# A hybrid encoder layer on 8 cores: first-supertile weights converted straight into the weight ring and stored from it

## The chip, the cores and the metric

The kernel runs as one program on the 8 cores of one Trainium2 chip. Each core has five engines with their own instruction streams: TensorE (PE; its weight loads are PEld), VectorE (DVE), ScalarE (ACT), GpSimd (POOL) and SyncE (SP), and 16 DMA engines, fed by queues: q1 holds what SP issues, q10 what ScalarE issues, q0 what GpSimd issues (a transfer that converts the type is issued by GpSimd in this kernel). The metric is device time in microseconds of the slowest core.

## The reference

The layer gets 16 prompt sequences of 2048 rows and 2 long sequences of 8192 rows, 16 meta rows ahead of each, and computes for every sequence, with weights in f32 on input:

```
z = rms_norm(h, norm_g) @ w_in                 # q | k | v | u | g
a = window_attention(rope(q), rope(k), v, sink) @ w_attn_out
f = fourier_mix(u) @ w_fourier                 # real part of a 2-D FFT over rows and 128 channels
gates = sigmoid(g + b_gate)
h = h + (gates[:D] * a + gates[D:] * f) @ w_out
h = h + square(relu(rms_norm(h, norm_mlp_g) @ w_up)) @ w_down
y = rms_norm(h, norm_final_g), meta rows dropped
```

D is 1024, the hidden width of the last part 4096, attention has 8 query heads and 2 key heads in a band of three 128-row blocks.

## The kernel before, in words

Each core owns two prompt sequences and a quarter (2048 rows) of a long one, 6144 rows in all, cut into 12 supertiles of 512 rows. The program has two blocks, with every engine joining at the end of the first.

**Block 1.** Tile stage: 17 tiles of 128 rows (meta rows and the first prompt sequence) are normed, transposed and projected to q, k, v and u; the results go to DRAM scratch (xnT_scr, qT_scr, kT_scr, V_scr, u_p). In tiles 4 to 11 GpSimd also folds the Fourier weights (`fold`, `folded`, lines 1353 to 1369: load two f32 tiles, add and subtract, store into waf_bf). Then comes the list `front`: the Fourier transform of that sequence in 24 A steps (TensorE over u, result ya stored into y_p), then 35 B steps in 7 groups (loads yb from y_p, a result in `frame`), with the 13 attention steps of supertile 0 between them, 7 after the A steps and one after each of the first six B groups. GpSimd stores the finished frame with 6 transfers into fT_scr; SP waits for them (line 1310) at the end of its block. ya has three buffers, so an A step of a fourth group waits for the first group's store; yb has two, so each group's y_p is loaded when the group two before it is done.

**Weights.** Matmuls use bf16. `pool_cast` (line 1010) issues from GpSimd's queue a DMA from the f32 weight in DRAM to a bf16 copy in DRAM: 8 gate chunks, 4 attention-output halves, 4 output, 16 up and 16 down chunks. One is issued after each tile from the second on (16 in the tile stage), 16 more beside the `front` steps, the last 16 in supertile 0. A chunk is 128 x 2048 bf16 elements, 512 KB, and is loaded by `load_chunk` (line 1044) from SP's queue into a ring of 7 buffers; it waits for the cast group of four (S_cast) in supertile 0, and for the last use of the chunk 7 places back. A supertile uses 48 chunks: 8 g with 4 af between them, 4 out, 16 up, 16 dn. The first 7 are loaded in block 1.

**Block 2**, for each supertile: gates (line 1459), attention and Fourier products (lines 1470, 1475), merge on DVE and POOL (lines 1694, 1728), output projection (1484, 1493), second norm and transposes (1428), up projection (1444, 1510) with the next supertile's attention mixed in (`mixes`; scores 1154, sink and value products 1162, 1176, 1183; masks on POOL at 1241; reciprocal of the denominators on DVE at 1225), squared relu (1651, 1711), down projection (1523) with tiles of later sequences mixed in. GpSimd's instructions stand in that order too: the merge of each of 8 column groups c, then the masks. SP issues 12 chunks, then the next q, k, V and Fourier loads, then 20 chunks with the first x loads of the next tiles among them, then the rest one by one.

Of the kernel before, what the change touches and what calls it, by code (L numbers as in the profile page):

```python
# [21 lines left out]
NA_P, NB_P, NBO_P = 86, 24, 24  # L22
# [147 lines left out]
def build_program():  # L170
# [13 lines left out]
    w_g = din("w_g", [8, 128, 2048])  # L184
# [143 lines left out]
    def sig(name, step=1):  # L328
        return Sig(nc, es, name, step)
# [5 lines left out]
    S_cast = [sig("cast%d" % i) for i in range(12)]  # L335
# [12 lines left out]
    S_xh, S_yo = slots("xh_in", 4), slots("y_out", 4)  # L348
    S_xnl, S_fl, S_ql = sig("xnT_in", 16), sig("fT_in", 16), sig("qkv_in", 16)
    S_ring, S_dnu = slots("ring", RING), sig("dn_used")  # L350
    S_ssq2, S_sq2, S_rs2, S_xn2 = [sig(n) for n in ("ssq2", "sq2", "rs2", "xn2")]
    S_mask, S_pv, S_rcp, S_den = [sig(n) for n in ("mask", "pv", "rcp", "den")]
    S_merge, S_sqr, S_fin = [sig(n) for n in ("merge", "sqr", "fin")]
# [656 lines left out]

    def pool_cast(e, k):

        def cast(dst, src, g):
            e.dma_start(out=dst.rearrange("p (a b) -> p a b", b=1024),
                        in_=src.rearrange("p (a b) -> p a b", b=1024)).then_inc(S_cast[g].sem, 16)
        if k < 8:
            cast(wg_bf[k], w_g[k], k // 4)
        elif k < 12:
            e.dma_start(out=waf_bf[k - 8, :, 0:1024], in_=w_ao[k - 8, :, :]).then_inc(S_cast[2].sem, 16)
        elif k < 16:  # L1020
            cast(wout_bf[k - 12], w_out[k - 12], 3)
        elif k < 32:
            cast(wup_bf[k - 16], w_up[k - 16], k // 4)
        else:
            cast(wdn_bf[k - 32], w_dn[k - 32], k // 4)

    chunks, chunk_no = [], {}
    for st in range(12):
# [7 lines left out]

    def chunk_src(n):
        kind, st, k = chunks[n]
        return {"g": (wg_bf, 0), "af": (waf_bf, 8), "out": (wout_bf, 12), "up": (wup_bf, 16), "dn": (wdn_bf, 32)}[kind] + (k,)

    def load_chunk(e, n):

        kind, st, k = chunks[n]
        src, first, k = chunk_src(n)
        if st == 0:
            g = (first + k) // 4
            e.wait_ge(S_cast[g].sem, 16 * 4)
            if g == 2:
                e.wait_ge(S_wfs.sem, S_wfs.after(3))
        if n >= RING:  # L1050
            pk, ps_, pi = chunks[n - RING]
            if pk == "g":
                filled(e, ("gf", ps_, pi))
            elif pk == "af":
                filled(e, ("f", ps_, 2 * pi + 1))
            elif pk == "out":
                filled(e, ("o", ps_, 3, 1))
            elif pk == "up":
                filled(e, ("up", ps_, 2 * pi + 1))
            elif pi % 8 == 7:  # L1060
                filled(e, ("dn", ps_, pi // 8, 3))
            else:
                e.wait_ge(S_dnu.sem, S_dnu.after(ps_ * 14 + pi // 8 * 7 + pi % 8))
        e.dma_start(out=ring[n % RING][:, :], in_=src[k, :, :]).then_inc(S_ring[n % RING].sem, 16)

    NS = 12

# [181 lines left out]
    with nc.Block() as block:  # L1249
# [21 lines left out]
        @block.sync  # L1271
        def _(e):
            e.dma_start(out=csf[:], in_=c_cs[:, :]).then_inc(S_wul.sem, 16)
            for g in range(4):
                e.dma_start(out=wut[:, g, :], in_=w_ut[g * 128:(g + 1) * 128, :]).then_inc(S_wul.sem, 16)
            e.dma_start(out=g1b[:], in_=g1[0:1, :].partition_broadcast(128)).then_inc(S_g1.sem, 16)
            for i in range(3):
                sp_x(e, i)
            e.wait_ge(S_tabz.sem, S_tabz.after(0))
            for i in range(2):  # L1280
                sp_tables(e, i)
            e.dma_start(out=bg[:], in_=b_gate[:, :]).then_inc(S_csp.sem, 16)
            e.dma_start(out=own[:], in_=c_own[:, :]).then_inc(S_csp.sem, 16)
            e.dma_start(out=g2b[:], in_=g2[0:1, :].partition_broadcast(128)).then_inc(S_csp.sem, 16)
            e.dma_start(out=g3b[:], in_=g3[0:1, :].partition_broadcast(128)).then_inc(S_csp.sem, 16)
            e.dma_start(out=sinke[0:64, :], in_=sinkd[0:1, 4:8].partition_broadcast(64)).then_inc(S_sink.sem, 16)
            e.dma_start(out=sinke[64:128, :], in_=sinkd[0:1, 0:4].partition_broadcast(64)).then_inc(S_sink.sem, 16)
            for (kind, x, m) in tile_slots(*segs[0])[1:]:
                sp_slot(e, kind, x, m)
            stores_done(e, segs[0][1])  # L1290
            for j in range(len(F0.ucs)):
                sp_uc(e, F0, j)
            e.wait_ge(S_wfs.sem, S_wfs.after(3))
            e.dma_start(out=qT[:, :, :], in_=qT_scr[0:4, :, :].rearrange("t p c -> p t c")).then_inc(S_ql.sem, 16)
            e.dma_start(out=kT[:, 0:640], in_=kT_scr[0, :, 0:640]).then_inc(S_ql.sem, 16)
            e.dma_start(out=Vp[:, 0:5, :], in_=V_scr[0, 0:5, :, :].rearrange("k p c -> p k c")).then_inc(S_ql.sem, 16)
            for m in range(F0.last("A") + 6):
                sp_fourier(e, F0, m)
            e.dma_start(out=xnT[:].rearrange("p t a b -> p t (a b)"), in_=xnT_scr[0:4, :, :].rearrange("t p c -> p t c")
                        ).then_inc(S_xnl.sem, 16)  # L1300
            for n in range(RING):
                load_chunk(e, n)
                if n < 4:
                    for m in range(F0.last("A") + 6 + 5 * n, F0.last("A") + 11 + 5 * n):
                        sp_fourier(e, F0, m)
            for m in range(F0.last("A") + 26, len(F0.steps)):
                sp_fourier(e, F0, m)
# [44 lines left out]
        def _(e):  # L1352
# [35 lines left out]
            for (kind, x, m) in tile_slots(*segs[0])[1:]:  # L1388
                pool_slot(e, kind, x, m)
                if kind == "U":  # L1390
                    if 4 <= x < 12:
                        (folded if x % 2 else fold)((x - 4) // 2)
                    if x >= 1:
                        pool_cast(e, late)
                        late += 1
            stores_done(e, segs[0][1])
            e.dma_start(out=F0.tb[0:2 * NB_P].rearrange("p a b c d -> p (a b c d)"), in_=c_tb_p[:, :]
                        ).then_inc(F0.S_tb.sem, 16)
            for (kind, x, m) in front:
                if kind == "att":  # L1400
                    pool_attention(e, 0, x, m)
                else:
                    pool_fourier(e, F0, m)
                    if m % (3 if m < NB_P else 4) == 0 and late < 32:
# [3 lines left out]
            assert late == 32  # L1408

    with nc.Block() as block:  # L1410

        @block.tensor
        def _(e):
# [2 lines left out]
                return ring[chunk_no[(kind, st, k)] % RING][:, at:at + n]  # L1416

            def landed(kind, st, k):
                n = chunk_no[(kind, st, k)]
                e.wait_ge(S_ring[n % RING].sem, S_ring[n % RING].after(n // RING))  # L1420

            def transposed(st, t):
                e.wait_ge(S_xn2.sem, S_xn2.after(st * 4 + t))
# [110 lines left out]
        def _(e):  # L1534
# [189 lines left out]
        def _(e):  # L1724
            for st in range(NS):
                for c in range(8):
                    freed(e, ("f", st, c))
                    e.tensor_tensor(out=mT[:, c, :], in0=tmps[(2 * c) % 4][:, :], in1=tmps[(2 * c + 1) % 4][:, :],  # L1728
                                    op=ALU.add).then_inc(S_merge.sem, 1)
                    if st == 0 and c % 2 == 1:  # L1730
                        pool_cast(e, 32 + c // 2)
                if st == 0:
                    for k in range(2):
                        filled(e, ("o", 0, 1 + k, 1))
                        pool_cast(e, 36 + k)
                for (what, f) in mixes[st]:
                    if what != "U":
                        pool_attention(e, st + 1, what, f)
                    elif st == 0 and f % 3 == 2:
                        filled(e, ("up", 0, f))  # L1740
                        pool_cast(e, 38 + f // 3)
# [64 lines left out]
```

## Time and profile before

| what | us |
|---|---|
| median of 3 runs (lowest, highest) | 3206.01 (2985.97, 3285.67) |
| the profiled execution, its own time | 2999.59 |
| its span, slowest core | 2998.1 |
| TensorE busy in it | 2710.9 (90%) |
| VectorE, ScalarE, GpSimd busy | 1364.7, 1079.0, 604.0 |

TensorE is busy nine tenths of the span, but not evenly: in the page's 40 slices its busy share begins with 5644588 and stays at 9 or 8 from there on, while the DMA row begins with 8997698. All stretches below are counted from the start of the span. Supertile 0 begins at 341.89 us, its down projection at 484.43.

### The profile page before, as it was taken

The page shows a single profiled execution, that of the slowest core. Times are in us where ns is not written, and L with a number is a line of the kernel's source. Part 1 is how long each engine was busy: PE and PEld are TensorE (multiplying, and loading weights), DVE is VectorE, ACT ScalarE, POOL GpSimd, SP SyncE. Part 2 cuts the span into 40 slices and gives each one's busy share as a digit, 9 for nine tenths or more (in the row PEclk, how much of TensorE's full clock was granted, in tenths as well). Part 3 has the DMA queues.
Part 4 walks back from the last instruction along what each step waited for, and adds up shares of the span by engine and source line. Part 5 has one row for each costly group of instructions (what it writes and reads, how often), then busy time and mean ns, then how long its engine had stood idle before and what let it go on. Part 6 is the DMA issues. An engine that isn't in the chain of part 4 may idle for free.

```text
span 2998.1 us, 50350 instructions; the slowest of 8 cores (2959.1 to 2998.1 us)
## 1 busy us (share of the span) xinstructions
PE 2710.9 (90%) x16357; PEld 1339.9 (45%) x16357; DVE 1364.7 (46%) x1902; ACT 1079.0 (36%) x2108; POOL 604.0 (20%) x712
## 2 busy tenths in 40 slices
PE   5644588999999999999999999999889999999998
PEld 4421244544554544443554444444334444444453
DVE  3323245456446436346554634634524625345241
ACT  3322134444444334134454433424313424143230
POOL 2532222212222112012331211201111202012100
PEclk9875699999999999999999999999999999999997
DMA  8997698664664574665565567475576464464642
GB/s 185 219 170 154 182 200 214 207 226 148 209 230 141 181 244 144 186 217 166 198 230 177 167 189 251 152 269 190 145 150 210 153 206 154 155 225 141 204 150 96
DMA packets 191145, 557.25 MB, mean 186 GB/s; under 512 B 39109, under 2 KB 61501, under 8 KB 189891
## 3 DMA queue, kind: packets, MB, share of 16 engines
q1 hardware_dynamic: 172063, 481.73, 50.5%
q0 software_dynamic: 15664, 60.58, 10.1%
q10 hardware_dynamic: 3168, 11.72, 1.0%
q8 instruction: 143, 2.34, 0.3%
q14 instruction: 107, 0.88, 0.1%
HBM read 501.41 MB, written 105.11 MB: 202 GB/s over the span
## 4 chain that ended last, share of the span: by engine, by line
PE 74%; DMA 7%; DVE 4%; issue 2%; ACT 1%; SPq 0%; DVEq 0%; ACTq 0%; POOLq 0%
PE ps L1523 20%; PE ps L1510 17%; PE ps L1459 10%; PE ps L588 4%; PE ps L1493 4%; PE ps L1470 3%; PE ps L1475 3%; PE ps L595 2%; PE ps L1183 2%; DMA sb<-wup_bf 2%; DMA sb<-y_s 1%; PE ps L1484 1%; PE ps L1444 1%; PE ps L577 1%; PE ps L1154 1%
## 5 line engine op out<-in xcount | busy, mean ns | idle before, releaser
L1523 PE MATMUL ps<-sb,sb 128*128 128x512 bf16 x3072 | 753.0, 388 | 0.2
L1510 PE MATMUL ps<-sb,sb 128*128 128x512 bf16 x2688 | 609.1, 380 | 10.8 <-DMA sb<-wup_bf 10.8
L1523 PEld LDWEIGHTS ps<-sb,sb 128*128 128x128 bf16 x3072 | 293.4, 99 | 329.4 <-issue 54.7
L1510 PEld LDWEIGHTS ps<-sb,sb 128*128 128x128 bf16 x2688 | 260.9, 98 | 326.5 <-issue 18.8
L1711 DVE TENSOR_TENSOR sb<-sb 128x512 bf16<-128x512 f32 x384 | 266.0, 716 | 282.2 <-ACT sb L1651 279.1
L1651 ACT ACTIVATE sb<-ps 128x512 f32<-128x512 f32 x384 | 225.4, 598 | 402.7 <-PE ps L1510 365.2
L1459 PE MATMUL ps<-sb,sb 128*128 128x512 bf16 x1536 | 351.3, 382 | 17.8 <-PEq L1249 17.8
L1241 POOL TENSOR_TENSOR sb<-sb,sb 128x512 bf16<-128x512 bf16 x184 | 210.7, 1164 | 644.8 <-ACT sb L1192 644.8
L1694 DVE TENSOR_TENSOR sb<-ps,sb 128x512 f32<-128x512 f32 x192 | 131.5, 690 | 335.7 <-PE ps L1470 316.4
L1728 POOL TENSOR_TENSOR mT<-sb,sb 128x512 bf16<-128x512 f32 x96 | 121.3, 1264 | 777.9 <-DVE sb L1694 777.9
L1685 DVE TENSOR_TENSOR sb<-ps,sb 128x512 f32<-128x512 f32 x192 | 130.9, 688 | 306.3 <-PE ps L1523 258.4
L1459 PEld LDWEIGHTS ps<-sb,sb 128*128 128x128 bf16 x1536 | 151.3, 99 | 203.0 <-issue 25.9
L1632 ACT ACTIVATE sb<-ps,sb 128x512 f32<-128x512 f32 x192 | 129.7, 687 | 304.1 <-PE ps L1459 302.5
L588 PE MATMUL ps<-sb,sb 128*128 128x512 bf16 (+1 forms) x784 | 193.7, 392 | 2.0 <-DVE sb L904 1.8
L1225 DVE RECIPROCAL sb<-sb 128x512 f32<-128x512 f32 x48 | 160.9, 3353 | 5.0
L1192 ACT ACTIVATE sb<-ps 128x512 bf16<-128x512 f32 x280 | 151.7, 599 | 7.5 <-PE ps L1154 7.3
L1610 ACT ACTIVATE xn<-sb 128x1024 bf16<-128x1024 f32 x48 | 50.1, 1044 | 276.9 <-DVE sb L1685 276.9
L798 ACT ACTIVATE sb<-ps 128x512 bf16<-128x512 f32 (+1 forms) x98 | 58.5, 597 | 224.7 <-PE ps L588 212.8
L854 DVE SCALAR_TENSOR_TENSOR sb<-sb,sb,sb 128x1024 bf16<-128x1024 f32 (+1 forms) x99 | 133.5, 1349 | 10.3
L1493 PE MATMUL ps<-sb,mT 128*128 128x512 bf16 x576 | 130.2, 379 | 0.0
L588 PEld LDWEIGHTS ps<-sb,sb 128*128 128x128 bf16 (+1 forms) x784 | 76.5, 100 | 100.3 <-issue 19.3
L1470 PE MATMUL ps<-sb,sb 128*128 128x512 bf16 x384 | 101.6, 388 | 14.2 <-DMA sb<-fT_scr 7.7
(133 smaller groups left out, 2767.6 us busy)
## 6 DMA issues: line engine op xcount, KB each, us to landing
sb<-wup_bf SPq DMA_DIRECT2D x192, 512.0 KB, 4.1
sb<-wdn_bf SPq DMA_DIRECT2D x192, 512.0 KB, 3.7
sb<-wg_bf SPq DMA_DIRECT2D x96, 512.0 KB, 5.8
sb<-xsr SPq DMA_DIRECT2D x81, 512.0 KB, 5.5
sb<-xp SPq DMA_DIRECT2D x64, 512.0 KB, 6.6
sb<-waf_bf SPq DMA_DIRECT2D x48, 512.0 KB, 6.8
sb<-wout_bf SPq DMA_DIRECT2D x48, 512.0 KB, 4.9
yp<-sb SPq DMA_DIRECT2D x32, 512.0 KB, 4.2
```

The costliest lines, as they stand in the source:

```text
L588: ins = e.matmul(b.tile[0:nu, :], lhsT=xt[:, kt, 0:nu], rhs=Wu[:, kt, :], start=(kt == 0), stop=(kt == 7))
L854: e.scalar_tensor_tensor(out=xns[i % 3][0:n, :], in0=xst[i % 4][0:n, :], scalar=stat(i, 2)[0:n, :], in1=g1b[0:n, :], op0=ALU.mult, op1=ALU ...
L1192: e.activation(out=pts[(2 * j + h) % 4][:, :], in_=b.tile[:, :], func=AF.Exp, scale=0.125).then_inc(b.free, 1)
L1225: e.reciprocal(out=t1[:, :], in_=t1[:, :]).then_inc(S_rcp.sem, 1)
L1241: e.tensor_tensor(out=p_, in0=p_, in1=mk, op=ALU.mult).then_inc(S_mask.sem, 1)
L1459: ins = e.matmul(b.tile[:, :], lhsT=chunk("g", st, c, kt * 256 + off, 128), rhs=xnT[:, :, kt, :], start=(kt == 0), stop=(kt == 7))
L1470: ins = e.matmul(b.tile[:, :], lhsT=chunk("af", st, c // 2, (c % 2) * 512 + g * 128, 128), rhs=aT[:, g, :], start=(g == 0), stop=(g == 3))
L1493: ins = e.matmul(b.tile[:, :], lhsT=mT[:, c, t * 128:(t + 1) * 128], rhs=chunk("out", st, c // 2, (c % 2) * 1024 + hf * 512, 512), start=( ...
L1510: ins = e.matmul(b.tile[:, :], lhsT=chunk("up", st, f // 2, kt * 256 + (f % 2) * 128, 128), rhs=xnT[:, :, kt, :], start=(kt == 0), stop=(k ...
L1523: ins = e.matmul(b.tile[:, :], lhsT=actT[:, i * 4 + f, t * 128:(t + 1) * 128], rhs=chunk("dn", st, hf * 8 + i, f * 512, 512), start=(i == ...
L1651: e.activation(out=relus[f % 4][:, :], in_=b.tile[:, :], func=AF.Relu).then_inc(b.free, 1)
L1711: e.tensor_tensor(out=actT[:, f, :], in0=relus[f % 4][:, :], in1=relus[f % 4][:, :], op=ALU.mult).then_inc(S_sqr.sem, 1)
```

## The change

Ring chunks of kinds g, out and up of supertile 0 are no longer cast into DRAM and then loaded. GpSimd issues one converting DMA from the f32 weight into the ring buffer (`pool_direct`, new); SP waits until it has landed and stores the buffer into the bf16 copy in DRAM, from which supertiles 1 to 11 load as before. TensorE waits for the landing in the ring (S_dir), not for the store. A buffer is reused when it has been used and, for such a chunk, stored (S_keep). The attention-output, Fourier and down weights keep the old way. Casts are in another order and at other places: attention output at tiles 2 to 5, three down chunks at tiles 7, 9, 11, the direct loads of the first five g chunks at tiles 12 to 16, nine down chunks beside `front`, the last four in supertile 0's up projection; the other 23 direct loads follow the use of the chunk 7 places back. Two more edits: five of the 13 attention steps of supertile 0 stand ahead of the A steps, four after them, two among the B steps, two behind them, with the q, k, V loads for them moved into the tile stage; and the wait for the 6 stores of fT moves from the end of SP's first block to the load of fT in the second.

```
         if k < 4:
             e.dma_start(out=waf_bf[k, :, 0:1024], in_=w_ao[k, :, :]).then_inc(S_cast[0].sem, 16)
         else:
             e.dma_start(out=wdn_bf[k - 4].rearrange("p (a b) -> p a b", b=1024),
                         in_=w_dn[k - 4].rearrange("p (a b) -> p a b", b=1024)).then_inc(S_cast[k // 4].sem, 16)
...
+    direct = [n for n in range(48) if chunks[n][0] in ("g", "out", "up")]
+    def slot_free(e, n):
         if n >= RING:
             pk, ps_, pi = chunks[n - RING]
+            if n - RING in kept:
+                chunk_kept(e, n - RING)
...
+    def load_chunk(e, n):
+        kind, st, k = chunks[n]
+        dst, k = chunk_src(n)
+        if n in kept:
+            chunk_landed(e, n)
+            e.dma_start(out=dst[k, :, :], in_=ring[n % RING][:, :]).then_inc(S_keep[n % RING].sem, 16)
+            return
...
+    def pool_direct(e, n):
+        kind, st, k = chunks[n]
+        src = {"g": w_g, "out": w_out, "up": w_up}[kind]
+        slot_free(e, n)
+        e.dma_start(out=ring[n % RING][:, :].rearrange("p (a b) -> p a b", b=1024),
+                    in_=src[k].rearrange("p (a b) -> p a b", b=1024)).then_inc(S_dir[n % RING].sem, 16)
+    def pool_directs(e, kind, k):
+        for n in direct:
+            if n >= RING and chunks[n - RING][0] == kind and chunks[n - RING][2] == k:
+                pool_direct(e, n)
...
-    front = F0.of("A") + first_mix[:7]
+    front = first_mix[:5] + F0.of("A") + first_mix[5:9]
     for k, s in enumerate(F0.of("B")):
         front.append(s)
-        if k % 5 == 4 and k // 5 < 6:
-            front.append(first_mix[7 + k // 5])
+        if k in (9, 14):
+            front.append(first_mix[9 if k == 9 else 10])
+    front += first_mix[11:]
...
+            for m in range(len(F0.steps)):
                 sp_fourier(e, F0, m)
+                if m in (0, 4, 8, 12, 16, 18, 20):
+                    load_chunk(e, nxt)
+                    nxt += 1
...
-            e.wait_ge(S_fo[0].sem, 16 * 6)
...
-                    if kind == "U": ... if x >= 1: pool_cast(e, late)
+                    if 2 <= x < 6 or x in (7, 9, 11):
                         pool_cast(e, late)
+                    if x in (12, 13, 14, 15, 16):
+                        pool_direct(e, direct[x - 12])
...
-                if st == 4:
-                    e.wait_ge(S_fo[1].sem, 16 * 6)
+                if st in (0, 4):
+                    e.wait_ge(S_fo[st // 4].sem, 16 * 6)
...
+                    if st == 0:
+                        pool_directs(e, "g", c)
+                        if c % 2 == 1:
+                            pool_directs(e, "af", c // 2)
                 if st == 0:
+                    for k in range(4):
+                        pool_directs(e, "out", k)
                 for (what, f) in mixes[st]:
                     if what != "U":
                         pool_attention(e, st + 1, what, f)
+                    elif st == 0 and f % 2 == 1:
+                        pool_directs(e, "up", f // 2)
+                        if f in (7, 13, 19, 25):
+                            pool_cast(e, 16 + (f - 7) // 6)
```

## Rows read from the trace of the kernel before

**Rows 1.** Busy time by stretch: stretch, length, engines, clock, DMA share, GB/s.

```profile
core 5: us, PE busy (x) PEld busy (x) DVE busy (x) ACT busy (x) POOL busy (x), PEclk, DMA share, GB/s
...
60.00:182.00 122.00, 88.54 (x951) 63.79 (x947) 51.36 (x95) 46.51 (x124) 75.73 (x106) 0.90 0.96 209
...
202.00:246.00 44.00, 13.29 (x28) 3.34 (x26) 7.90 (x12) 7.12 (x12) 3.91 (x8) 0.50 0.90 154
246.00:262.00 16.00, 12.00 (x34) 2.56 (x30) 9.54 (x9) 7.17 (x13) 8.98 (x8) 0.61 0.59 147
262.00:325.00 63.00, 22.11 (x242) 11.62 (x242) 23.76 (x30) 14.35 (x28) 10.87 (x14) 0.50 0.90 183
...
342.00:400.00 58.00, 58.00 (x272) 26.24 (x270) 20.07 (x31) 18.85 (x30) 12.95 (x14) 0.96 0.75 172
400.00:485.00 85.00, 72.02 (x401) 33.26 (x400) 45.35 (x54) 34.51 (x64) 24.00 (x29) 0.96 0.96 194
...
620.00:2998.00 2378.00, 2290.75 (x13333) 1108.58 (x13330) 1114.93 (x1524) 870.28 (x1658) 418.59 (x447) 0.98 0.57 184
```

**Rows 2.** Waits (total, times, longest), 0 to 500 us; last row: 60 to 182.

```profile
PE ps L648 <- DMA sb<-y_p: 30.6, 5, 11.8
...
POOL wfo L1365 <- DMA wfab<-w_fb: 24.0, 4, 7.3
...
PE ps L1510 <- DMA sb<-wup_bf: 10.8, 3, 6.4
...
PE ps L613 <- DVE sb L895: 22.2, 14, 7.9
```

**Rows 3.** Waits of SP's own queue, 0 to 500 us.

```profile
SPq L1310 <- DMA fT_scr<-sb: 21.3, 1, 21.3
...
SPq L501 <- DMA y_p<-ya_p: 10.3, 1, 10.3
```

**Rows 4.** DMA queues, 455 to 473 us, last row 1768 to 1785: packets, MB, share.

```profile
q0 software_dynamic: 80, 1.57, 66.6%
q1 hardware_dynamic: 473, 1.56, 34.8%
...
q0 software_dynamic: 96, 1.34, 40.2%
```

**Rows 5.** Landing of ring loads (L1064) and of casts (L1014), to 620 us.

```profile
DMA to landing us min/median/max: 3.2/9.4/30.9
...
DMA to landing us min/median/max: 5.5/11.3/25.0
```

**Rows 6.** The chain that ended last, 0 to 500 us: start, length, what.

```profile
341.89 5.66 PE ps L1459 x16
...
370.00 3.45 PE ps L1459 x16
...
385.54 3.45 PE ps L1484 x16
...
400.33 20.61 DMA sb<-wup_bf
```

**Rows 7.** Instructions of POOL in order of time: start, length, what, idle before.

```profile
152.55 1.27 POOL L1365 TENSOR_TENSOR wfo<-wfab,wfab 128x512 bf16<-128x512 f32 x1 [2.92 <-DMA wfab<-w_fb]
...
355.40 1.26 POOL L1728 TENSOR_TENSOR mT<-sb,sb 128x512 bf16<-128x512 f32 x1 [3.91 <-DVE sb L1694]
...
376.12 1.26 POOL L1728 TENSOR_TENSOR mT<-sb,sb 128x512 bf16<-128x512 f32 x1 [3.91 <-DVE sb L1694]
```

**Rows 8.** Instructions of PE in order of time.

```profile
237.86 1.05 PE L627 MATMUL ps<-uc_p,sb 86*88 86x512 bf16 x2 [25.74 <-ACT ya_p L825]
...
341.89 3.57 PE L1459 MATMUL ps<-sb,sb 128*128 128x512 bf16 x8 [17.84 <-PEq L1249]
...
421.18 3.54 PE L1510 MATMUL ps<-sb,sb 128*128 128x512 bf16 x8 [6.42 <-DMA sb<-wup_bf]
```

**Rows 9.** The page's group of the reciprocal: busy, mean ns.

```profile
L1225 DVE RECIPROCAL sb<-sb 128x512 f32<-128x512 f32 x48 | 160.9, 3353 | 5.0
```

More of the change, by code:

```diff
@@ L334, in build_program @@
     S_cpool, S_csp, S_sink = sig("c_pool"), sig("c_sp"), sig("sink")
-    S_cast = [sig("cast%d" % i) for i in range(12)]
+    S_cast = [sig("cast%d" % i) for i in range(5)]
     S_sexp, S_vz = [sig(n) for n in ("sexp", "vz")]
@@ L350, in build_program @@
     S_ring, S_dnu = slots("ring", RING), sig("dn_used")
+    S_keep, S_dir = slots("kept", RING), slots("direct", RING)
     S_ssq2, S_sq2, S_rs2, S_xn2 = [sig(n) for n in ("ssq2", "sq2", "rs2", "xn2")]
@@ L1038, in chunk_src, with chunk_landed, chunk_kept @@
         kind, st, k = chunks[n]
[L1039 to L1049, printed above, removed]
+        return {"g": wg_bf, "af": waf_bf, "out": wout_bf, "up": wup_bf, "dn": wdn_bf}[kind], k
+    direct = [n for n in range(48) if chunks[n][0] in ("g", "out", "up")]
+    kept = {n: sum(1 for o in direct[:i] if o % RING == n % RING) for i, n in enumerate(direct)}
+    loaded = {n: sum(1 for o in range(n % RING, n, RING) if o not in kept) for n in range(len(chunks)) if n not in kept}
+    def chunk_landed(e, n):
+        s_, m = (S_dir[n % RING], kept[n]) if n in kept else (S_ring[n % RING], loaded[n])
+        e.wait_ge(s_.sem, s_.after(m))
+    def chunk_kept(e, n):
+        e.wait_ge(S_keep[n % RING].sem, S_keep[n % RING].after(kept[n]))
+    def slot_free(e, n):
         if n >= RING:
             pk, ps_, pi = chunks[n - RING]
+            if n - RING in kept:
+                chunk_kept(e, n - RING)
             if pk == "g":
@@ L1063, in load_chunk @@
                 e.wait_ge(S_dnu.sem, S_dnu.after(ps_ * 14 + pi // 8 * 7 + pi % 8))
-        e.dma_start(out=ring[n % RING][:, :], in_=src[k, :, :]).then_inc(S_ring[n % RING].sem, 16)
+    def load_chunk(e, n):
[5 more added lines that the diff above has]
+            return
+        if st == 0 and kind == "af":
+            e.wait_ge(S_cast[0].sem, 16 * 4)
+            e.wait_ge(S_wfs.sem, S_wfs.after(3))
+        elif st == 0:
+            e.wait_ge(S_cast[1 + k // 4].sem, 16 * 4)
+        elif st == 1 and n - 48 in kept:
+            chunk_kept(e, n - 48)
+        slot_free(e, n)
+        e.dma_start(out=ring[n % RING][:, :], in_=dst[k, :, :]).then_inc(S_ring[n % RING].sem, 16)
+    def pool_direct(e, n):
+        kind, st, k = chunks[n]
+        src = {"g": w_g, "out": w_out, "up": w_up}[kind]
+        slot_free(e, n)
+        e.dma_start(out=ring[n % RING][:, :].rearrange("p (a b) -> p a b", b=1024),
[4 more added lines that the diff above has]
+                pool_direct(e, n)
     NS = 12
@@ L1289, in _ @@
                 sp_slot(e, kind, x, m)
+                if (kind, x) == ("P", 14):
+                    e.wait_ge(S_wfs.sem, S_wfs.after(3))
+                    stores_done(e, 7)
+                    e.dma_start(out=qT[:, :, :], in_=qT_scr[0:4, :, :].rearrange("t p c -> p t c")).then_inc(S_ql.sem, 16)
+                    e.dma_start(out=kT[:, 0:640], in_=kT_scr[0, :, 0:640]).then_inc(S_ql.sem, 16)
+                    e.dma_start(out=Vp[:, 0:5, :], in_=V_scr[0, 0:5, :, :].rearrange("k p c -> p k c")
+                                ).then_inc(S_ql.sem, 16)
             stores_done(e, segs[0][1])
@@ L1292, in _ @@
                 sp_uc(e, F0, j)
[L1293 to L1297, printed above, removed]
-                sp_fourier(e, F0, m)
[L1299 to L1307, printed above, removed]
+            nxt = 0
+            for m in range(len(F0.steps)):
+                sp_fourier(e, F0, m)
+                if m in (0, 4, 8, 12, 16, 18, 20):
+                    load_chunk(e, nxt)
+                    nxt += 1
+                if m == F0.last("A"):
+                    e.dma_start(out=xnT[:].rearrange("p t a b -> p t (a b)"),
+                                in_=xnT_scr[0:4, :, :].rearrange("t p c -> p t c")).then_inc(S_xnl.sem, 16)
+            assert nxt == RING
             for t in range(4):
                 e.dma_start(out=xh[:, t, :], in_=x_src(0, t)).then_inc(S_xh[t].sem, 16)
-            e.wait_ge(S_fo[0].sem, 16 * 6)
         @block.scalar
@@ L1403, in _ @@
                     pool_fourier(e, F0, m)
-                    if m % (3 if m < NB_P else 4) == 0 and late < 32:
+                    if (m % 6 == 5 if m < NB_P else m % 5 == 4) and late < 16:
                         filled(e, F0.key(m))
@@ L1407, in _ @@
                         late += 1
-            assert late == 32
+            assert late == 16
     with nc.Block() as block:
```

28 lines of the change are left out of this document (5 added, 23 removed).

## The prediction

> **What bounds the kernel now.** I read the span of the slowest core first, 2998.1 us, then busy time by stretch [rows 1], then waits, then the queues. From 620 us on TensorE is busy 2290.75 of 2378 us and the DMA engines 57%; the change leaves the order of work there alone. What it touches lies before 485 us, where the rows read the other way: from 60 to 182 us the DMA share is 0.96, in 202 to 246 and 262 to 325 it is 0.90 with TensorE busy 13.29 of 44 and 22.11 of 63 us at a granted clock of 0.50 (the 1.2 GHz level). The first block is bound by transfers; supertile 0 (342 to 485) is bound by TensorE, with a DMA share of 0.75 and then 0.96.
>
> The waits say which transfers [rows 2, 3, 8]. In the tile stage the gpsimd queue waits 24.0 us in four waits for the Fourier weights it folds, queued around casts on its own queue. In the Fourier A steps TensorE stands 25.74 us until 237.86 because a store of ya has not left its buffer. Before the B steps SP waits 10.3 us for the last such store. Inside the B steps TensorE waits 30.6 us in 5 waits for y_p. At the block's end SP waits 21.3 us for the fT stores and TensorE 17.84 us for the block to end. In supertile 0 it waits 10.8 us for up-projection chunks.
>
> Why are they late? Compare the two queues in one stretch [rows 4]: from 455 to 473 us the gpsimd queue moved 1.57 MB in 80 packets and 66.6% of 16 engines, so a packet of a cast occupies its engine for at least 0.666 x 18 x 16 / 80 = 2.4 us; the SP queue moved the same volume in 473 packets at 34.8%, 0.21 us each. A 512 KB cast costs 3.99 us of all engines (0.666 x 18 / 1.57 x 0.524), a 512 KB plain move 2.10. The longest landing of a ring load is 30.9 us against a median of 9.4 [rows 5], and the chain stands 20.61 us on one at 400.33 [rows 6]. A ring load is 512 KB in packets of 3.3 KB (1.56 MB in 473), some ten on each engine: 30.9 us is 3.1 for each, so nearly every one waited behind a cast packet. By the Trainium skill (DMA: Bandwidth & Descriptors, Queues, rings and completion order) an engine alternates between the queues that have work and changes over only after a whole packet. By that rule the trace's 30.9 us is explained by packet length, and step 2 below would give 20 us; by volume alone it would give 7.
>
> A cast into SBUF exists at 1768 us: 1.34 MB in 96 packets at 40.2% of 17 us, so 2.67 us for 512 KB and 1.1 us a packet [rows 4]. Rows of 1024 elements can only make its packets smaller. I price a direct conversion at 2.67 us; the upper bound is the cast's 3.99.
>
> **The change, part by part, against this execution's 2999.6 us** (span 2998.1 and 1.5 around it; the three runs shown have a median of 3206.0, 6.9% above it, and a lowest of 2986.0; my sum refers to 2999.6).
>
> Casts. Block 1 issues 28 full casts and 4 halves; after it 12 full ones (w_down), 4 halves and 5 direct loads. Its 7 ring loads become 5 stores and 2 loads, equal volume. Supertile 0 issues 16 casts now; then 4 and 23 direct loads (3 gate, 4 out, 16 up), with 23 loads turned into stores.
>
> 1. Tile stage. Between a fold's loads and its use no full cast stands any more (a half one in the first). The fourth fold, with half casts around it, waited only 2.92 us [rows 7]. 24.0 - 4 x 2.92 = **12 us**, on the path since rope waits behind the fold and TensorE waits 22.2 us for it [rows 2]. Bounds 5 (DMA volume decides) and 20. Full casts fall from 12 to 3, 5 directs and 3.8 us of q/k/V loads (0.94 MB, moved here) come: 0.96 x 122 - 36 + 13 + 4 = 98 us in 110, which fits.
> 2. A steps. 5 casts were issued ahead of the stall, now 2: 12 us less. q/k/V loads gone: 3.8 less. Up to four ring moves added at 2.1: 8.4 more. By volume 7 us; if small packets wait behind whole cast packets, the stall ends when two casts instead of five have drained, up to 20. I take **13**, the middle, as both mechanisms show.
> 3. Store ahead of B. Casts issued just before it fall from 3 to 1, yet three ring moves lie there: of 10.3 us I take **4** (0 to 6).
> 4. B steps. 8 casts become 5 (12 us), 7 ring moves leave (14.7): 26.7 us of transfer in a stretch that waits 30.6. One y_p load still takes its own latency after each step: **18** (8 to 26).
> 5. Block end. SP's wait for the fT stores goes into block 2's fT load, so gate chunk 0 runs early. Late next is the fT load itself, which chunk 0 covered: TensorE comes to its first aT product 5.66 us after 341.89 [rows 6] with no wait, and I take the load to need most of that. **2** (0 to 6). The attention steps moved ahead of A fill TensorE's idle time there; where they stood they were covered by y_p loads. Zero; without that cover they would have cost their 12.00 us of TensorE [rows 1]. The two steps put last lie under the fT store.
> Front sum: 12 + 13 + 4 + 18 + 2 = **49 us** (20 to 78).
>
> 6. Supertile 0, gate and out. gpsimd now issues a chunk when one seven places back is used and stored. Second gate chunk merged at 356.7, so chunk 5 is issued near 357.1 and needed at 370.0: slack 12.9 [rows 6, 7]. Sixth merge ends at 377.4, its second out chunk goes at 377.9 and is needed two chunks into the product that begins at 385.54 (eight in 3.45 us, so 387.3): slack 9.4. The next four go when the out products are done, 400.33 [rows 6], and the first is needed at 421.18 - 6.42 = 414.8: slack 14.4 [rows 8]. With landing time L the stalls add, since gpsimd follows TensorE: L - 12.9, L - 9.4, L - 14.4, each not below zero. At L = 11.3, the casts' median [rows 5], **2 us** lost. Bounds: 0 at the shortest 5.5; 38 at the longest 25.0.
> 7. Up stage. Transfers in 400 to 485: 0.96 x 85 = 82 us now; minus 10 casts (40), plus 13 directs (35) and 4 casts (16): 93 us. In 85 us that is over by 8; against it stand the 10.8 us of waits of ring loads behind 4 us packets, which thin out. I charge **8** (-11 to +20: all waits gone, or directs priced as casts, 17 more). Behind gpsimd's new waits for a chunk's store stand the attention masks, behind SP's waits for landings the q/k/V and first x loads; with 30 us between a chunk's issue and use they are in time.
> 8. SP issues as many transfers as before; its 28 stores wait for a landing where they waited for a group of casts, and supertile 1's loads wait for stores long done. Zero, under cover of the same ring distance.
> Sum: 49 - 2 - 8 = 39: **2960 us**.
>
> **Rivals.**
> - A: forecast, 2960 (own range 2938 to 2985). Chance 0.60.
> - B: packet length is nearly everything. Front at 70, up waits gone (+10): 2999.6 - 80 = 2920; half way, 2930. For it: the stall at 237.86 and the 30.9 us landing. Against: 12 casts into DRAM remain in the block. 0.17.
> - C: what the front wins, supertile 0 gives back. L = 18, from queued directs and stores, costs 17; the up stage 15; front 35: 2997. For it: share 0.96 there and 11 more conversions. 0.15.
> - D: slower. Direct loads land as late as the slowest cast row. L = 25 costs 38, the up stage 11, the front gives only its volume bound 20: 2999.6 - 20 + 49 = 3029. The point: 3L - 36.7 equals front less up stage, L = 25.9 at 49 - 8 and L = 15.2 at 20 - 11. Against it: that landing is at one point of a saturated stretch. 0.04.
> - E: VectorE holds gpsimd's issue. The page's reciprocal lasts 3.35 us [rows 9]; one such hold at each of the three slacks costs 10: 2970. The issues in the rows beside busy VectorE last 0.5 us each, so I give it 0.02. By the Trainium skill (SBUF — State Buffer, SBUF: two separate sides) descriptors written by GpSimd wait while VectorE runs a two-port mode.
> - F: the change does not do what it says to the front: transfers there are bound by volume that merely moves, gain 10: 2990. 0.02.
>
> **Numbers.** A change within 2% (60 us, about what a measurement of this kernel can tell from none) reaches from 2940 to 3060. Below 2940: most of B and a tail of A, 0.19. Above 3060: part of D beyond its price, 0.02. The range 2922 to 2999 leaves out D and the edges of B and C, 2 in 10.
>
> **What would show each step.** Folding waits near 3 us (1). The gap before the eighth A step under 13 us (2). y_p waits near 12 us and B in about 45 us (4). Supertile 0's first gate product 45 us earlier, right after the last attention step, with a gap of some 15 us before its first aT product (5). Direct loads landing near 11 us; gaps before gate chunk 5 and out chunk 2 (6); TensorE waits on direct chunks in the up stage, masks late (7). From supertile 1 on nothing may change. I am wrong if the A gap stays over 20 us, or if gpsimd stands in the wait for a stored chunk while TensorE waits for a mask.

## The result and the profile after

The ratio of the changed kernel's time to that of the kernel before is 0.9917, with a 95% interval of 0.9894 to 0.9940: 0.8% faster, within the 2% band. The profiled execution took 2963.85 us against 2999.59 before. The medians as given, 3044.82 and 3101.91 us, contain executions in which one die ran at a lower clock for a reason that is not the kernel's; the ratio leaves them out. A second measurement beside later experiments gave 0.9922 (0.9907 to 0.9936). The forecast was 2960 with a range of 2922 to 2999, a gain of 39 us, ratio 0.987. The gain is 25 us (0.0083 of 2991): the way was right, the size was not, and the measured median lies outside the stated range. The two profiled executions differ by more, 35.7 us, because core 5 by itself took 2391.2 us from supertile 1 to the end before and 2377.8 after, where the mean over the eight cores did not move (2370.9 and 2371.0). That the one time 2963.85 came within 4 us of the forecast is luck.

Where it came from is best read as stage lengths, in us, means over the eight cores of each profiled execution. All are counted between starts of products on TensorE. "A steps" and "B steps" run from the first to the last start of their line, "A to B" and "B to gate" from that last start to the first start of the next line; the others run from the first start of one line to the first start of the next, beginning at the start of the span and ending at its end.

| kernel | A begins | A steps | A to B | B steps | B to gate | gate to down | down to supertile 1 | supertile 1 to end |
|---|---|---|---|---|---|---|---|---|
| before | 199.2 | 42.1 | 15.4 | 62.0 | 19.0 | 143.7 | 123.1 | 2370.9 |
| changed | 188.9 | 34.7 | 14.2 | 41.2 | 16.6 | 165.3 | 118.5 | 2371.0 |

The first block gained 42 us (337.7 to 295.6), supertile 0 up to its down projection lost 21.6, the down projection gained 4.6, and from supertile 1 on nothing moved. On core 5, the slowest in both, the first and last start of the gate and the down products of supertile 0 in the changed kernel are these; [rows 8] has the gate's start before, 341.89:

```profile
L1495 PE MATMUL ps<-sb,sb x128: 379/379/634, 299.9 to 346.1; 128*128 128x512 bf16 x128
L1559 PE MATMUL ps<-sb,sb x256: 379/379/631, 467.9 to 583.7; 128*128 128x512 bf16 x128
```

The stretches of [rows 1], read again in the changed kernel (stretch, length, busy time of each engine, granted clock, DMA share, GB/s):

```profile
202.00:246.00 44.00, 15.68 (x54) 4.37 (x54) 11.90 (x15) 9.04 (x17) 8.74 (x10) 0.50 0.82 192
...
262.00:325.00 63.00, 35.94 (x252) 17.65 (x252) 16.83 (x23) 13.06 (x21) 13.09 (x16) 0.66 0.54 133
...
342.00:400.00 58.00, 35.12 (x236) 19.07 (x235) 18.93 (x29) 14.83 (x27) 7.30 (x11) 0.82 0.98 226
400.00:485.00 85.00, 75.22 (x384) 33.06 (x383) 49.29 (x56) 37.24 (x72) 25.25 (x31) 0.94 1.01 236
```

Where TensorE had 58.00 busy us of 58 before, it has 35.12, with the DMA share up from 0.75 to 0.98. The saturated stretch has moved from the first block into supertile 0. First the waits that answer to [rows 2, 3] (total, times, longest; 0 to 500 us), then TensorE's own in supertile 0 (280 to 500 us), all on core 5:

```profile
POOL wfo L1400 <- DMA wfab<-w_fb: 17.8, 4, 5.7
...
PE ps L649 <- DMA sb<-y_p: 25.3, 5, 7.7
...
SPq L1042 <- DMA sb<-w_up: 84.6, 15, 13.5
```

```profile
PE ps L1196 <- DMA sb<-V_scr: 18.9, 1, 18.9
PE ps L1559 <- DMA sb<-wdn_bf: 9.8, 1, 9.8
...
PE ps L1520 <- DMA sb<-w_out: 3.2, 1, 3.2
PE ps L1506 <- DMA sb<-waf_bf: 2.6, 1, 2.6
```

The folds and y_p wait less. The waits of the up products for ring chunks (10.8 us before) are gone. In their place TensorE stands 18.9 us before the first attention step of supertile 1 for V, and 9.8 us before the first down chunk. SP stands 84.6 us in 15 waits for up chunks to land, and the q, k and V loads are behind the first three of them in its order, and behind those for the gate and output chunks.

The queues from 342 to 400 us (packets, MB, share of 16 engines) give the price of a direct conversion, since q0 carries nothing else there but directs: 0.576 x 58 / 5.67 x 0.524 = 3.09 us for 512 KB, and 3.62 in the 17 us before it (last row, 325 to 342 us). The forecast took 2.67, from a transfer of 1.34 MB in 96 packets [rows 4], 14 KB each; the directs have 5.67 MB in 1569, 3.6 KB each.

```profile
q0 software_dynamic: 1569, 5.67, 57.6%
q1 hardware_dynamic: 3197, 7.40, 40.1%
...
q0 software_dynamic: 447, 1.67, 67.9%
```

### The profile page after: what moved, and what is told of

The parts are those of the page before. It is cut to its first block, busy times and chain, and to the rows that moved or that the text cites. A ratio compares the mean times of both kernels' runs of the same rounds, so it can differ in the third digit from the quotient of the medians.

```text
span 2962.3 us, 50401 instructions; the slowest of 8 cores (2939.1 to 2962.3 us)
## 1 busy us (share of the span) xinstructions
PE 2701.7 (91%) x16357; PEld 1340.7 (45%) x16357; DVE 1363.8 (46%) x1902; ACT 1078.7 (36%) x2108; POOL 604.4 (20%) x712
## 4 chain that ended last, share of the span: by engine, by line
PE 73%; DMA 8%; DVE 4%; issue 2%; ACT 1%; SPq 0%; DVEq 0%; POOL 0%; ACTq 0%; POOLq 0%
PE ps L1559 20%; PE ps L1546 17%; PE ps L1495 9%; PE ps L589 5%; PE ps L1529 3%; PE ps L1506 3%; PE ps L1511 3%; PE ps L596 2%; PE ps L1217 2%; DMA sb<-y_s 1%; PE ps L1480 1%; PE ps L1188 1%; PE ps L578 1%; PE ps L1520 1%; DMA sb<-w_up 1%
## 5 line engine op out<-in xcount | busy, mean ns | idle before, releaser
L1259 DVE RECIPROCAL sb<-sb 128x512 f32<-128x512 f32 x48 | 160.9, 3353 | 5.0
L855 DVE SCALAR_TENSOR_TENSOR sb<-sb,sb,sb 128x1024 bf16<-128x1024 f32 (+1 forms) x99 | 132.4, 1338 | 10.3
L1506 PE MATMUL ps<-sb,sb 128*128 128x512 bf16 x384 | 101.1, 386 | 14.9 <-DMA sb<-fT_scr 8.1
```

The costliest lines, as they stand in the source:

```text
L855: e.scalar_tensor_tensor(out=xns[i % 3][0:n, :], in0=xst[i % 4][0:n, :], scalar=stat(i, 2)[0:n, :], in1=g1b[0:n, :], op0=ALU.mult, op1=ALU ...
L1259: e.reciprocal(out=t1[:, :], in_=t1[:, :]).then_inc(S_rcp.sem, 1)
L1506: ins = e.matmul(b.tile[:, :], lhsT=chunk("af", st, c // 2, (c % 2) * 512 + g * 128, 128), rhs=aT[:, g, :], start=(g == 0), stop=(g == 3))
```

## The experiments

Two readings stand against each other. **V**: what counts is the volume of transfers in a stretch where something waits for one. **P**: what counts is packet length, small packets standing behind the long ones of a cast. In supertile 0 a third, **S**: SP's order of waits makes the loss. Ratios are to the kernel before, with 95% intervals. Stage lengths are means over eight cores, as in the table above. Two executions of one kernel (the change and e11, e9 and e12) differ by up to 2.9 us in one of these stages. e7 and e8 leave out most of the up-projection weights, so they have no ratio.

| run | A begins | A steps | A to B | B steps | B to gate | gate to down | down to supertile 1 | ratio |
|---|---|---|---|---|---|---|---|---|
| e1 | 198.8 | 44.7 | 14.2 | 61.8 | 17.9 | 145.4 | 123.0 | 1.0030 |
| e3 | 186.1 | 32.9 | 18.2 | 45.8 | 16.1 | 165.2 | 118.5 | 0.9913 |
| e4 | 188.7 | 34.7 | 14.7 | 42.8 | 16.6 | 160.9 | 119.1 | 0.9902 |
| e5 | 189.6 | 34.8 | 14.3 | 55.5 | 19.0 | 152.2 | 121.6 | 0.9945 |
| e6 | 190.9 | 34.7 | 14.9 | 54.6 | 18.8 | 142.7 | 119.7 | 0.9907 |
| e7 | 189.1 | 34.8 | 15.2 | 42.5 | 16.6 | 147.8 | 121.5 | |
| e8 | 199.5 | 19.4 | 14.3 | 44.1 | 16.5 | 128.9 | 122.7 | |
| e9 | 186.1 | 34.8 | 14.6 | 42.2 | 16.7 | 144.5 | 126.6 | 0.9871 |
| e10 | 187.8 | 34.3 | 14.7 | 31.0 | 16.3 | 163.3 | 121.9 | 0.9881 |
| e11 | 189.5 | 34.9 | 14.9 | 41.6 | 16.6 | 165.9 | 118.8 | 0.9922 |
| e12 | 188.9 | 35.1 | 14.7 | 41.6 | 16.6 | 144.7 | 123.7 | 0.9873 |

**e1, short packets in the kernel before.**

```
-    wup_bf = scratch("wup_bf", [16, 128, 2048])       # wg_bf, wout_bf, wdn_bf alike
+    wup_bf = scratch("wup_bf", [16, 128, 2176])
-            cast(wup_bf[k - 16], w_up[k - 16], k // 4)
+            cast(wup_bf[k - 16, :, 0:2048], w_up[k - 16], k // 4)
```

> The kernel before, with rows of the bf16 weight copies in DRAM laid 2176 elements apart instead of 2048, so that a cast cannot merge its rows into 32 KB packets; bytes, issues and waits are the same. Theory P (small-packet transfers stand behind whole cast packets): the gap before the eighth A step falls from 25.7 us to under 15, the longest landing of a ring load from 30.9 us to under 20, the first gate product comes 15 to 25 us earlier than 341.9, and the ratio to the kernel before is 0.992 to 0.996. Theory V (the volume of the transfers decides): gate start and ratio do not move (341 +- 4 us, 0.998 to 1.002).

Measured: 1.0030 (1.0018 to 1.0042), slower. No stage is shorter than before by more than 1.2 us, the A steps are 2.6 longer, and the gate starts at 337.4 in the mean, where it was 337.7 (from 325.9 to 347.8 over the cores, before from 332.4 to 344.2). The long stall in the A steps did not go: on the slowest core, 0, TensorE stands 28.52 us until 245.55, now for a load of u (`uc_p`) and no longer for a store of ya. The packets did change: from 455 to 473 us on that core q0 has 385 packets for 1.38 MB, where core 5 had 80 for 1.57 before [rows 4]. A cast costs 0.556 x 18 / 1.38 x 0.524 = 3.80 us of all engines, against 3.99, so the volume stayed. The second row has the landings of ring loads to 620 us on core 0:

```profile
q0 software_dynamic: 385, 1.38, 55.6%
...
DMA to landing us min/median/max: 3.5/7.1/35.3
```

On the same core of the kernel before, the ring loads have this row:

```profile
DMA to landing us min/median/max: 3.5/7.4/35.7
```

Over the eight cores the medians of ring loads are 7.4 to 9.4 us before and 6.4 to 9.7 in e1, the longest 29.0 to 36.4 and 31.9 to 40.5. P is refuted as the cause of the front's waits: a load can land after 35 us among short packets as well as among long ones.

**e2, the new order alone, in the kernel before.** Attention steps, q, k, V loads and the fT wait as in the change; nothing converted directly.

```
+    front = first_mix[:5] + F0.of("A") + first_mix[5:9]
...
-            e.wait_ge(S_fo[0].sem, 16 * 6)
...
+                if st in (0, 4):
+                    e.wait_ge(S_fo[st // 4].sem, 16 * 6)
```

> The kernel before with one part of the change alone: the new places of the thirteen attention steps, the q, k, V loads in the tile stage and the fT wait in the second block; all conversions and ring loads as before. Theory O (the new order of attention and the moved wait bring a part of the front's 42 us): first gate product 8 to 15 us earlier, ratio near 0.996. My prediction's accounting (those edits are under cover, at most 2 + 3.8 us): gate start 336 to 342, ratio 0.998 to 1.000.

Measured: 1.0004 (0.9993 to 1.0016), so theory O does not hold. On cores 4 to 7 of its profile (granted clock 0.950 to 0.955), against the same cores before, A begins 8.3 us later (207.1 to 198.8), the A steps take 4.3 less, A to B 2.5 more, and the gate starts at 343.8 instead of 336.5; the ratio shows neither this loss nor a gain.

**e3, that order undone in the changed kernel** (the reverse edit).

> The changed kernel with that part undone: attention steps, q, k, V loads and the fT wait as in the kernel before; the conversions straight into the ring stay. Under my accounting the front keeps nearly all it gained: gate start 299 to 308, ratio 0.991 to 0.994 against the kernel before. Under theory O it loses 8 to 15 us: gate start 308 to 318, ratio 0.995 or more.

Measured: 0.9913 (0.9889 to 0.9937), the same as the change. A step earlier in one stage is given back in the next: A to B takes 4.0 us more and the B steps 4.6 more, while A begins 2.8 earlier and takes 1.8 less; the gate starts 3.5 later. e2 and e3 together show that the direct conversions and the new places of the casts carry the gain, and the order of attention nothing that a ratio can tell.

**e4, q, k, V loads of supertile 1 early.**

```
+                if st == 0:
+                    load_qkv(1)
                 for k in range(12):
                     load_chunk(e, nxt)
...
+                    if st:
                         load_qkv(st + 1)
```

> The changed kernel with SP issuing supertile 1's q, k and V loads at the start of supertile 0, ahead of its waits for landed chunks. Theory S (what was lost in supertile 0 is SP's order: these loads stand behind waits for conversions to land): the 18.9 us gap before the first attention product goes and is not replaced; supertile 0 up to the down projection shortens by 12 to 19 us (168 us on the slowest core to about 152), ratio to the kernel before about 0.986. Theory V (the transfers of supertile 0, share 0.98 and 1.01, are the bound): the gap moves to the up chunks or the down chunks and supertile 0 shortens by less than 6 us, ratio 0.990 to 0.992.

Measured: 0.9902 (0.9883 to 0.9922); gate to down 160.9, 4.4 less. The wait for V is gone, and others stand in its place (core 5, 280 to 500 us):

```profile
PE ps L1559 <- DMA sb<-wdn_bf: 14.4, 1, 14.4
PE ps L1217 <- POOL sb L1275: 12.7, 8, 5.2
```

That is V's picture: with the engines at a share of 1, whoever is served first only passes the wait on.

**e5, the last four casts moved to the B steps.**

```
-                    if (m % 6 == 5 if m < NB_P else m % 5 == 4) and late < 16:
+                    if (m % 6 == 5 if m < NB_P else m % 4 == 0) and late < 20:
...
-                        if f in (7, 13, 19, 25):
-                            pool_cast(e, 16 + (f - 7) // 6)
```

> The changed kernel with the last four casts of w_down taken out of supertile 0 and issued among the B steps of the first block, where the DMA share is 0.54 (nine casts beside B steps instead of five). Theory V (supertile 0 is bound by the volume of its transfers): first gate product to first down product shortens from 165 us (mean of cores) by 10 to 16, since four casts are 4 x 3.9 us; the B steps lengthen by 0 to 6; ratio to the kernel before 0.986 to 0.989. Theory S (SP's order of waits decides): that stretch shortens by less than 4 us, ratio 0.991 to 0.993.

Measured: 0.9945 (0.9924 to 0.9966), no better than the change (the two intervals overlap) and not the 0.986 to 0.989 that V gave. Supertile 0 did what V says, 13.1 us less for four casts (16 expected at most). The surprise is the B steps: 14.3 us more where I had allowed 6, 3.6 us for each cast, almost its whole transfer time. The share of 0.54 on which I had built was that of 262 to 325 us, most of which lies behind the B steps in the changed kernel; its B steps themselves have 0.74:

```profile
241.00:284.00 43.00, 16.82 (x233) 10.95 (x234) 14.64 (x22) 11.11 (x22) 4.81 (x7) 0.50 0.74 165
```

A B group waits for its own y_p load, and these waits account for it: in the mean over the eight cores they grow from 24.1 us to 38.7. On the slowest core of that run TensorE waits 47.0 us for y_p in 6 waits, where the changed kernel's waits 25.3:

```profile
PE ps L649 <- DMA sb<-y_p: 47.0, 6, 16.1
```

A share below one is no free room when the stage is a chain of single transfers.

**e6, e4 and e5 together.**

> Both edits together: four casts moved to the B steps, and SP's q, k, V loads for supertile 1 at the start of supertile 0. If volume was what kept the early loads from gaining, they gain once it is off: the stretch from gate to down products comes to 143 to 150 us, ratio to the kernel before 0.983 to 0.987. If the two remove the same wait, the result is that of the moved casts alone (0.986 to 0.989).

Measured: 0.9907 (0.9883 to 0.9930), outside what was expected, since the B steps keep their 13 us. In supertile 0, though, the early loads now gain 9.5 us (152.2 to 142.7), twice what they gained with the engines full (4.4): the loss there has both parts, and S's part shows in full only once V's is out. 142.7 is what the kernel before needed.

**e7, thin stores of the up chunks.**

```
+            w = 128 if kind == "up" else 2048
-            e.dma_start(out=dst[k, :, :], in_=ring[n % RING][:, :]).then_inc(S_keep[n % RING].sem, 16)
+            e.dma_start(out=dst[k, :, 0:w], in_=ring[n % RING][:, 0:w]).then_inc(S_keep[n % RING].sem, 16)
```

> The changed kernel with the stores of the up-projection chunks and their later loads cut to 128 of 2048 columns, so later supertiles multiply by stale weights; only supertile 0 is read. Every wait and issue stays. Theory V: 16 stores less are 15/16 x 16 x 1.65 = 25 us of transfers, and gate to down products shortens from 165 us by 12 to 25. Theory S: the waits stay, less than 5 us.

Measured: gate to down 147.8, 17.5 less for some 25 us of transfers taken away, with every wait left in its place: V. One thing is not separated. A thin store also lands sooner, and the next direct load into that buffer waits for it. In the changed kernel no wait of GpSimd ahead of a direct load in supertile 0 ends on such a store (its 52.4 us there on core 5 end on TensorE), but in e4 10.4 us do, in 3 waits.

**e8, thin casts of the up chunks in the kernel before.**

```
-            cast(wup_bf[k - 16], w_up[k - 16], k // 4)
+            e.dma_start(out=wup_bf[k - 16, :, 0:128], in_=w_up[k - 16, :, 0:128]).then_inc(S_cast[k // 4].sem, 16)
```

> The kernel before with the casts of the up-projection chunks and their ring loads cut to 128 of 2048 columns (the up product is not computed rightly); read for the first block alone: issues, waits, order stay, 15/16 of 16 casts' transfers (about 60 us of all engines) leave the A and B steps. Theory V (the front was bound by the volume of casts, not by how they reach the ring): first gate product from 338 us (mean of cores) to 295 or earlier, A steps at 30 or less, B steps at 42 or less. Theory T (the front's gain came with taking the ring loads out of the B steps and their waits): B steps stay above 52 us.

Measured: first gate product at 293.7, A steps 19.4, B steps 44.1. The 16 casts held the A steps for 22.7 us and the B steps for 17.9 with the ring loads still among the B steps: T is refuted, and, packet length being out by e1, V names the front. The kernel before, freed of that volume, reaches the changed kernel's gate start without a single direct conversion.

**e9, four casts into the down projection, and the loads early.**

```
-                        if f in (7, 13, 19, 25):
-                            pool_cast(e, 16 + (f - 7) // 6)
...
                     for (kind, x, m) in fill.get((st, p), []):
                         pool_slot(e, kind, x, m)
+                    if st == 0 and p in (5, 8, 11, 14):
+                        pool_cast(e, 16 + (p - 5) // 3)
```

> The changed kernel with supertile 1's q, k and V loads at the start of supertile 0 and the last four casts of w_down issued during supertile 0's down projection (DMA share 0.66 there, TensorE bound, the chunks needed about 90 us later). Theory V with the lesson of the casts moved into the B steps (a cast costs its own transfer time wherever someone waits for a transfer, and nothing where TensorE is the bound): the front stays at 296 us (mean of cores), gate to down products 141 to 148 us as with the casts in the B steps, down stage 118 to 123; ratio to the kernel before 0.981 to 0.986. If casts cost their time everywhere, the down stage grows by 10 or more and the ratio stays at 0.990.

Measured: 0.9871 (0.9827 to 0.9915), above the 0.981 to 0.986 expected. The front is as in the change, gate to down 144.5 as expected, but the down stage is 126.6 where 118 to 123 was. Cores 4 and 5 had a granted clock of 0.81 and 0.80 there (440 to 560 us) and took 140.8 and 135.8; the other six took 122.7 in the mean.

**e10, four more casts out of the B steps.**

```
-                    if (m % 6 == 5 if m < NB_P else m % 5 == 4) and late < 16:
+                    if (m % 6 == 5 if m < NB_P else m % 5 == 4) and late < 12:
...
-                            pool_cast(e, 16 + (f - 7) // 6)
+                            pool_cast(e, 12 + (f - 7) // 6)
```

> As e9, and four more casts of w_down leave the B steps of the first block for supertile 0's up projection. Theory V: B steps shorten from 42 us by 10 to 14 (3.6 us for each cast, what four casts added there), gate to down products grows back by 12 to 16 to about 158; so 0.981 to 0.987, no better than e9. If SP's order of waits and not volume had been the loss in supertile 0, gate to down products stays below 150 and the ratio falls under 0.981.

Measured: 0.9881 (0.9843 to 0.9919). Against e9, the B steps take 31.0, 11.2 less, and gate to down 163.3, 18.8 more (12 to 16 expected). The same exchange in the other direction: four casts are 11 to 14 us in the B steps and 13 to 19 in the up projection.

**e11 and e12, the change and e9 side by side on one chip.**

> The changed kernel itself, beside e12 on one chip, so that the two stand against the same runs of the kernel before. Ratio 0.990 to 0.994, as measured at first.

> The kernel of e9 again, on the same chip as e11. Theory V: faster than e11 by the 21 us that its stretch from gate to down products lost in e9 (165.3 to 144.5, mean of cores) less up to 8 in the down stage, so a ratio 0.004 to 0.007 below that of e11. If the gain of e9 was chance, the two agree within 0.002.

Measured: 0.9922 (0.9907 to 0.9936) and 0.9873 (0.9856 to 0.9891). The intervals do not touch: the version of e9 beats both kernels, by 0.5% the changed one and by 1.3% the one before. Its gate to down stage is 21.2 us shorter than e11's and its down stage 4.9 longer, 16 us together, where the ratios give 14.7 (0.0049 of 2991).

## Why the prediction missed

1. Tile stage: 12 us forecast, 10.3 measured (A begins 199.2 to 188.9). The folds still wait 17.8 us of 24.0, not 12: their waits fell by 6.2 us, so the reason given holds only in part.
2. A steps: 13 forecast, 7.4 measured. This is the step where I took the middle of two mechanisms. Volume alone had given 7; e1 shows no gain from the other. By the Trainium skill (DMA: Bandwidth & Descriptors, Queues, rings and completion order) an engine changes queues after a whole packet. No run here shows the change of queues itself. What I drew from it, that shorter packets free the small transfers, is contradicted by the 1.0030 of e1, and the measurement decides; so is my reading of the 30.9 us landing, as 35.3 us came about among packets of 3.6 KB. The gap in the A steps is now 16.27 us (25.74 before); I had asked for under 13.
3. Store ahead of B: 4 forecast, 1.2 measured, although three attention steps had left the stage. SP's wait for the store fell from 10.3 us to 8.2.
4. B steps: 18 forecast, 20.8 measured. That the number came near is in part luck. The forecast was in y_p waits, which were to fall to about 12 us. On core 5 they are still 25.3 us (30.6 before), and in the mean over the cores 24.1 (29.2). Inside its B steps, 20.5 us shorter, they fell by 9.1 us, the waits for VectorE and ScalarE by 5.2, and the attention products there from 11.5 us to 4.4. I had put the move of the attention steps at nothing because y_p loads covered them. With the cover gone, more of the y_p wait shows; e3, which puts them back, has 14.8 us of it on its slowest core, and B steps 4.6 us longer.
5. Block end: 2 forecast, 2.4 measured, but my picture was wrong. I expected the gate product right after the last attention step and then 15 us of gap. The block still ends first, 16.6 us after the B steps. On core 5 (start, length, engine, line, what) the six issues of fT hold GpSimd for 4.2 us, the masks of the two attention steps put last come after them, VectorE's reciprocal after those, and then the block ends:

```profile
284.57 4.20 POOL L983 DMA_DIRECT2D fT_scr<-sb  x6 [11.60 <-ACT sb L826]
288.78 2.26 POOL L1275 TENSOR_TENSOR sb<-sb,sb 128x512 bf16<-128x512 bf16 x2
...
290.08 0.59 PE L1217 MATMUL ps<-sb,sb 128*128 128x512 bf16 x1 [5.18 <-POOL sb L1275]
...
292.66 3.35 DVE L1259 RECIPROCAL sb<-sb 128x512 f32<-128x512 f32 x1
...
299.90 1.44 PE L1495 MATMUL ps<-sb,sb 128*128 128x512 bf16 x3 [8.13 <-PEq L1283]
```

A wait of SP was replaced by this tail, and "the two steps put last lie under the fT store" was wrong: they come after it. e3 has neither the two steps at the end nor the moved wait, and takes 16.1 us from B to gate, so neither order wins much. Taking away only the two steps was not tried.

Front sum: 49 forecast, 42 measured.

6. Gate and out: 2 forecast, 5.7 measured in the mean over the cores (43.3 to 45.1 from gate to the first output product, 24.1 to 28.0 from there to the first up product). The landing was mis-sized: the directs issued from 290 to 430 us on core 5 land after 14.4 us in the median, not 11.3 (12.3 with those of block 1), and the slack formula then gives 1.5 + 5.0 us. Core 5 shows 2.6 + 3.2 us of waits there, the first of them for an af chunk, which the sum did not have, and not for gate chunk 5.
7. Up stage: 8 forecast, 16.0 measured (76.2 to 92.2 from the first up to the first down product); with step 6 the stretch from gate to down lost 21.6 where I had 10. **This is the step that failed**, in three terms. A direct conversion costs 3.09 to 3.62 us, not 2.67: over 23 of them that is 10 to 22 us of transfers more than the sum held. The cast into SBUF from which I took the price had packets of 14 KB and not 3.6 KB; its stretch was nearly as full, with a DMA share of 0.93. I credited 10.8 us for waits behind long packets; those up-product waits did vanish, but in a full stretch they only changed place. And the sentence "with 30 us between a chunk's issue and use they are in time" was wrong for what stands behind SP's waits. The q, k and V loads were issued from 366.68 on, less than 12 us before TensorE asked for them at 378.6 (18.91 us of wait until 397.50). V's own load went at 368.63, 10.0 us ahead of its use, and landed after 28.6 us; in the kernel before it went at 387.93, 23.2 us ahead, and landed after 24.4, for a wait of 1.4 us. So 13 us of that wait are the later issue and 4 the longer landing. Of the whole loss 9.5 us is theirs once the volume is out (e5 to e6):

```profile
366.68 0.53 SPq L1584 DMA_DIRECT2D sb<-qT_scr  x1
...
397.50 0.62 PE L1196 MATMUL ps<-sb,sb 128*32 128x512 bf16 x4 [18.91 <-DMA sb<-V_scr]
```

8. SP's other waits: zero forecast, and none of supertile 1's shows.

Not forecast at all: the down stage is 4.6 us shorter. On core 5 the waits of its transposes for VectorE (line 577 before) fall from 8.7 us in 3 to 2.7 in 2; on the slowest core of e5, with a shorter stretch ahead of it, they are 8.7 again. I read it so that the tiles mixed into the down products are ready when these begin late, a part of the loss given back; no run tests this by itself.

Rival C named what happened, the front's win given back in supertile 0 at a DMA share near one, and gave it 2997, 3 us of gain; the measured gain of 25 us lies between C's and A's 39. B stood on packet length and is refuted by e1. For D, landings near 25 us on all three slacks did not come: on core 5 the directs land after 12.3 us in the median and 22.5 at most. E is not seen, as each of the 28 issues of a direct lasted 0.53 to 0.61 us. Nor is F: the front's volume did move and its time went with it.

The range was built against one execution, of 2999.6 us. By the ratio that becomes 2975 (0.9917 x 2999.6), inside the range. The four times of the changed kernel are 2963.85, 2970.45, 3119.19 and 3291.62, and their median is not inside: I had given no room to such long executions, although two of the three times shown before the change were 3206.01 and 3285.67.

## What to carry to other kernels

Moving transfers out of a saturated stretch is worth their own time there and costs it again wherever the next one waits for a transfer: make the sum over both stretches, and look for a stretch in which the compute engine is the bound and the data is needed much later (here the down projection: four casts cost 3.6 us each beside the B steps and at most 1.2 each there, 4.9 us for four in e12; e7, whose down products also begin early, is already 3.0 us above the change without any cast there). The DMA share does not tell the two apart (0.74 in the B steps, 0.66 from 485 to 620 us), the waits do. And before a queue gets a wait for a landing, list every load behind it with its deadline.

## What the runs showed of the hardware

- Cutting the packets of casts to less than a fifth of their mean size (80 for 1.57 MB against 385 for 1.38 MB) made the kernel 0.3% slower (e1), not faster. Ring loads had a median landing of 7.1 us instead of 7.4 on the same core, and the longest was 35.3 instead of 35.7.
- A cast of 512 KB from DRAM to DRAM costs 3.99 us of all 16 engines [rows 4]; the same conversion into SBUF 3.09 to 3.62 us in packets of 3.6 KB (DMA share 0.97 to 0.98), and 2.67 in packets of 14 KB (0.93).
- Beside a chain of single loads a cast cost 3.6 us of time at a share of 0.74 (e5), nearly its whole transfer.
